# 512 columns in branch A's projection with output banks of their own, and the root's spread as high and low diagonals in tile 1

**Profile.** The page is one execution under the profiler, slowest core; times in us unless marked ns, Lnnn a source line. Parts: engine busy times, 40 slices in busy tenths (PEclk is TensorE's granted clock), DMA queues, the critical chain, the costliest instruction groups (busy, mean ns, idle before and its releaser), DMA issues.

```text
span 389.6 us, 7459 instructions; the slowest of 8 cores (386.5 to 389.6 us)
## 1 busy us (share of the span) xinstructions
PE 380.2 (98%) x2770; PEld 365.0 (94%) x2770; DVE 272.4 (70%) x658; ACT 225.6 (58%) x418; POOL 242.0 (62%) x139
## 2 busy tenths in 40 slices
PE   8899999999999999999999999999999999999993
PEld 7788878999999999999999999999999999999882
DVE  2993674787578857867858777686787676755663
ACT  2861665377358548557547746745764867845432
POOL 1366505566867876776786786796757558676201
PEclk9899999999999999999999999999999999999998
DMA  7977426558546535445545544643644343576512
GB/s 183 323 222 202 161 95 176 171 179 242 181 116 200 173 112 169 160 129 157 162 152 156 172 118 148 193 141 109 178 155 139 109 162 101 173 204 210 181 54 108
DMA packets 25571, 63.09 MB, mean 162 GB/s; under 512 B 2752, under 2 KB 9920, under 8 KB 25536
## 3 DMA queue, kind: packets, MB, share of 16 engines
q1 hardware_dynamic: 23792, 59.74, 50.2%
q10 hardware_dynamic: 1744, 2.89, 2.0%
HBM read 59.21 MB, written 3.41 MB: 161 GB/s over the span
## 4 chain that ended last, share of the span: by engine, by line
PE 93%; DMA 2%; issue 2%; DVE 1%; ACT 1%; SPq 0%; POOLq 0%; POOL 0%; ACTq 0%
PE pg L1257 67%; PE pg L1265 6%; PE pg L1306 4%; PE pa L1372 3%; PE pO L1397 3%; PE pa L1382 3%; DMA work<-xt 2%; PE pa L1265 1%; PE pC L1265 1%; PE pa L1306 1%; PE pa L1257 1%; DVE work L1214 0%; PE pO L1275 0%; ACT work L847 0%; PE pO L1274 0%
## 5 line engine op out<-in xcount | busy, mean ns | idle before, releaser
L513 POOL TENSOR_TENSOR ws<-raw,ws 128x1024 fp32r<-128x1024 f32 x81 | 199.5, 2470 | 106.7 <-ACT ws L593 106.6
L1257 PE MATMUL pg<-h,ws 128*128 128x256 f32 (+2 forms) x1920 | 247.3, 288 | 0.0
L1257 PEld LDWEIGHTS pg<-h,ws 128*128 128x128 f32 x1920 | 242.6, 190 | 0.1
L593 ACT ACTIVATE ws<-raw 128x1024 fp32r<-128x1024 f32 x94 | 98.4, 1052 | 16.1 <-PE pa L1275 6.3
L906 DVE SCALAR_TENSOR_TENSOR pC<-work,pC 128x256 f32<-128x256 f32 x224 | 94.8, 481 | 0.7
L664 ACT ACTIVATE work<-work 128x216 f32<-128x216 f32 (+1 forms) x32 | 16.1, 504 | 16.6 <-DVE work L964 16.6
L1306 PE MATMUL pg<-ws,xg 128*128 128x512 f32 x72 | 21.8, 413 | 1.9 <-DVE xg L876 1.9
L1265 PE MATMUL pg<-ws,h 128*128 128x512 f32 x96 | 21.9, 389 | 0.0
L1265 PEld LDWEIGHTS pg<-ws,h 128*128 128x128 f32 x96 | 18.0, 188 | 3.7
L1257 PE MATMUL pg<-xg,ws 128*128 128x256 f32 x168 | 21.4, 284 | 0.0
L1257 PEld LDWEIGHTS pg<-xg,ws 128*128 128x128 f32 x168 | 20.6, 192 | 0.1
(11 more groups left out here) (164 smaller groups left out, 425.8 us busy)
## 6 DMA issues: line engine op xcount, KB each, us to landing
raw<-w SPq DMA_DIRECT2D x94, 512.0 KB, 3.8
work<-v_d SPq DMA_DIRECT2D x48, 60.0 KB
v_d<-work ACTq DMA_DIRECT2D x8, 256.0 KB, 2.4
work<-xt SPq DMA_DIRECT2D x7, 288.0 KB, 8.6
work<-et SPq DMA_DIRECT2D x8, 180.0 KB, 4.1
raw<-w SPq DMA_DIRECT2D x4, 256.0 KB, 6.8
work<-xo SPq DMA_DIRECT2D x1, 1024.0 KB, 8.6
work<-fg SPq DMA_DIRECT2D x1, 512.0 KB, 5.3
```

The source lines that it names most:

```text
L513: nc.gpsimd.tensor_tensor(ws[:, p % NS, 1, :], raw[:, p % NS, :], ws[:, p % NS, 0, :].bitcast(F32), ALU.subtract).then_inc(w_lo[p % NS], 1)
L593: nc.scalar.activation(ws[:, p % NS, 0, :], raw[:, p % NS, :], ACT.Copy).then_inc(w_hi, 1)
L1257: mm = nc.tensor.matmul(out, ws[:, p % NS, wpart, k * P:(k + 1) * P], src[:, k, xpart, cols], start=(k == 0 and xpart == 1), stop=(k == KT ...
```

**Timings so far.**

| what | value |
|---|---|
| timed runs | 389.74 and 407.41 us, median 398.58 |
| profiled execution | 391.4 us |
| its span on the slowest core | 389.6 us (all cores 386.5 to 389.6) |
| mean granted TensorE clock, slowest core | 0.992 |
| TensorE matmul busy | 380.2 us, 98% |
| VectorE, ScalarE, GpSimd busy | 272.4, 225.6, 242.0 us |
| share of the chain that ended last | TensorE 93% |

**Task.**

```python
def _layer(x, norm_g, w_in, b_gate, dw_w, dw_b, ln_g, ln_b, w_pw_a, rpb, w_o_b, w_out):
    h = _rmsnorm(x, norm_g)
    proj = h @ w_in                      # 1024 -> 9 x 1024
    a_val, a_glu, z_a, q, k, v, z_b, g_logits = jnp.split(proj, ...)
    y_a = (_conv_module(a_val, a_glu, dw_w, dw_b, ln_g, ln_b) * jax.nn.silu(z_a)) @ w_pw_a
    attn = _neighbourhood_attention(q, k, v, rpb)      # 16 heads of 64, windows of 8 x 16
    y_b = (attn * jax.nn.silu(z_b)) @ w_o_b
    gates = jax.nn.sigmoid(g_logits + b_gate)
    g_a, g_b = gates[..., :D_MODEL], gates[..., D_MODEL:]
    merged = g_a * y_a + g_b * y_b
    return x + merged @ w_out
...
# after the one layer: _rmsnorm(x, final_g)
```

**Patch.** There are two parts. In branch A's projection, a matmul with the high weights takes the high and low columns of `ta` together, 512 wide, so that the low half's result lands in the right half of the bank; the matmul with the low weights stays 256 wide. ScalarE then copies the right half to `low_a`, VectorE adds it to the left half, and the gate follows. The first half of OUT takes the banks pC and pO, which are no longer counted as taken by TA, and the second half takes the rotating banks. In the other part, the root is split into a high and a low part, each with its own diagonal (in the space of `pt`, not yet in use), and spread by F32R matmuls, two for each half of the columns, in place of one F32 matmul each; they stand in tile 1 of V's second half at k = 1, before in tile 0 at k = 7.

```diff
--- before.py
+++ after.py
@@ -134,6 +134,10 @@
         if group:
             self.done += 1
             self.index[what] = self.done
+
+    def borrow(self, what, bank):
+
+        self.bank[what] = (bank, self.uses[bank])
 
     def rotate(self, what):
         self.take(what, f"pg{self.turn % 3}")
@@ -182,15 +186,18 @@
         p.rotate(("YB", m))
     for what in ("VAR", "RLN"):
         p.rotate_a(what)
-    p.take(("TA", 0), "pC", False)
-    p.take(("TA", 1), "pO", False)
+    p.borrow(("TA", 0), "pC")
+    p.borrow(("TA", 1), "pO")
     p.rotate_a(("TA", 2))
     p.rotate_a(("TA", 3))
     for m in range(KT):
         p.rotate(("YA", m))
     for half in range(2):
         for t in range(2):
-            p.rotate(("OUT", half, t))
+            if half:
+                p.rotate(("OUT", half, t))
+            else:
+                p.take(("OUT", half, t), ("pC", "pO")[t])
     return p
 
 
@@ -294,7 +301,11 @@
         vb_at = at[0]
 
         vb = take(2 * 2 * CHUNKS * P).rearrange("p (b j g d) -> p b j g d", b=2, j=2, g=CHUNKS)
-        diag = work[:, vb_at:vb_at + TT * P]
+
+        ptf = pt[:].rearrange("p g h s j q -> p (g h s j q)")
+        diag_hi, diag_lo = ptf[:, 0:TT * P], ptf[:, TT * P:2 * TT * P]
+        rs_hi, ones_r = ptf[:, 2 * TT * P:2 * TT * P + TT], ptf[:, 2 * TT * P + 8:2 * TT * P + 8 + P]
+        rs_lo = work[:, vb_at:vb_at + TT]
         rbs = work[:, vb_at + TT * P:vb_at + TT * P + KV]
         m1 = work[:, t_at:t_at + KT * OWN].rearrange("p (k t) -> p k t", k=KT)
         sq = work[:, ln_at:ln_at + KT * OWN].rearrange("p (k t) -> p k t", k=KT)
@@ -302,6 +313,7 @@
         res = work[:, k_at:k_at + 2 * D].rearrange("p (t d) -> p t d", t=2)
         sqj = work[:, c_at:c_at + CH]
         squares = work[:, c_at + CH:c_at + CH + CH // 2]
+        low_a = work[:, c_at + 2 * CH:c_at + 3 * CH].rearrange("p (b t) -> p b t", b=2)
 
         assert ln_at + (KT + 2) * OWN <= bt_end and at[0] <= 21820
 
@@ -342,7 +354,8 @@
         ya_ok, mt_ok, mg_hi = (sem(n) for n in ("ya_ok", "mt_ok", "mg_hi"))
         fg_ok, wgt_ok, osq_ok, oms_ok, ors_ok, y_ok, y0_ok = (sem(n) for n in (
             "fg_ok", "wgt_ok", "osq_ok", "oms_ok", "ors_ok", "y_ok", "y0_ok"))
-        res_ok, osq_own = sem("res_ok"), sem("osq_own")
+        res_ok, osq_own, low_ok, whole_ok = sem("res_ok"), sem("osq_own"), sem("low_ok"), sem("whole_ok")
+        rs_ok, ones_ok = sem("rs_ok"), sem("ones_ok")
 
         def rows_of(t):
             return min(P, KV - t * P)
@@ -542,6 +555,7 @@
             nc.gpsimd.memset(ones, 1.0).then_inc(const_ok, 1)
             nc.gpsimd.memset(half, -0.5).then_inc(const_ok, 1)
             nc.gpsimd.memset(ident, 0.0).then_inc(const_ok, 1)
+            nc.gpsimd.memset(ones_r.bitcast(F32), 1.0).then_inc(ones_ok, 1)
             pool.wait_ge(const_ok, 3)
             nc.gpsimd.affine_select(out=ident, in_=ident, compare_op=ALU.not_equal, fill=1.0, base=0,
                                     pattern=[[-1, P]], channel_multiplier=1).then_inc(const_ok, 1)
@@ -830,6 +844,10 @@
             for m in range(KT):
                 p = PIECE[("YA", m)] + LEAD
                 split_hi(p)
+                act.wait_ge(g_done, PLAN.index[("YA", m)])
+                if m >= 2:
+                    act.wait_ge(whole_ok, m - 1)
+                nc.scalar.activation(low_a[:, m % 2, :], bank_of(("YA", m))[:, OWN:2 * OWN], ACT.Copy).then_inc(low_ok, 1)
                 act.wait_ge(mt_ok, m + 1)
                 nc.scalar.activation(mg[:, m, 0, :], bank_of(("YA", m))[:, 0:OWN], ACT.Copy, scale=0.5).then_inc(mg_hi, 1)
             for p in range(PIECE[("YA", KT - 1)] + LEAD + 1, NP_):
@@ -1046,8 +1064,14 @@
             dve.wait_ge(rstd_ok, 1)
             dve.wait_ge(const_ok, 4)
             nc.vector.tensor_scalar(rv, rstd, 0.5, None, ALU.mult).then_inc(rv_ok, 1)
-            nc.vector.tensor_tensor(diag.rearrange("p (t n) -> p t n", n=P), ident.unsqueeze(1).to_broadcast([P, TT, P]),
-                                    rstd.unsqueeze(2).to_broadcast([P, TT, P]), ALU.mult).then_inc(diag_ok, 1)
+            nc.vector.tensor_scalar(rs_hi, rstd, 1.0, None, ALU.mult).then_inc(rs_ok, 1)
+            dve.wait_ge(rs_ok, 1)
+            nc.vector.tensor_tensor(rs_lo, rstd, rs_hi.bitcast(F32), ALU.subtract).then_inc(rs_ok, 1)
+            nc.vector.tensor_tensor(diag_hi.rearrange("p (t n) -> p t n", n=P), ident.unsqueeze(1).to_broadcast([P, TT, P]),
+                                    rs_hi.bitcast(F32).unsqueeze(2).to_broadcast([P, TT, P]), ALU.mult).then_inc(diag_ok, 1)
+            dve.wait_ge(rs_ok, 2)
+            nc.vector.tensor_tensor(diag_lo.rearrange("p (t n) -> p t n", n=P), ident.unsqueeze(1).to_broadcast([P, TT, P]),
+                                    rs_lo.unsqueeze(2).to_broadcast([P, TT, P]), ALU.mult).then_inc(diag_ok, 1)
             dve.wait_ge(par_in, 16)
             nc.vector.tensor_scalar(hb, par[:, :, I_BGA:I_BGB + 1], 0.5, None, ALU.mult).then_inc(hb_ok, 1)
             nc.vector.tensor_scalar(par[:, :, 0:TAPS], par[:, :, 0:TAPS], 0.5, None, ALU.mult).then_inc(dw_ok, 1)
@@ -1180,8 +1204,10 @@
                     layernorm(m)
                 split_lo(PIECE[("YB", m)] + LEAD)
             for m in range(KT):
-                dve.wait_ge(g_done, PLAN.index[("YA", m)])
+                dve.wait_ge(low_ok, m + 1)
                 b = bank_of(("YA", m))[:, 0:OWN]
+                nc.vector.tensor_tensor(b, b, low_a[:, m % 2, :], ALU.add).then_inc(whole_ok, 1)
+                dve.wait_ge(whole_ok, m + 1)
                 nc.vector.scalar_tensor_tensor(b, ga[:, m, :], 1.0, b, ALU.add, ALU.mult).then_inc(ya_ok, 1)
                 dve.wait_ge(ya_ok, m + 1)
                 nc.vector.tensor_tensor(b, m1[:, m, :], b, ALU.add).then_inc(mt_ok, 1)
@@ -1259,6 +1285,23 @@
                 if KT - 1 in ks:
                     mm.then_inc(g_done, 1)
 
+            def wide_group(p, what, src, ready=None, asides=()):
+
+                out, both = bank_of(what), src.rearrange("p k s t -> p k (s t)")
+                claim(what)
+                for k in range(KT):
+                    if ready is not None:
+                        pe.wait_ge(*ready(k))
+                    if (what[1], k) in asides:
+                        asides[what[1], k]()
+                    if k:
+                        nc.tensor.matmul(out[:, 0:OWN], ws[:, p % NS, 1, k * P:(k + 1) * P], src[:, k, 0, :], start=False, stop=False)
+                    mm = nc.tensor.matmul(out[:], ws[:, p % NS, 0, k * P:(k + 1) * P], both[:, k, :], start=(k == 0),
+                                          stop=(k == KT - 1))
+                    if k == 0:
+                        nc.tensor.matmul(out[:, 0:OWN], ws[:, p % NS, 1, 0:P], src[:, 0, 0, :], start=False, stop=False)
+                mm.then_inc(g_done, 1)
+
             def token_products(out, src, k, t0, rows, p, lo_shift=0):
 
                 for xpart, wpart in PASSES:
@@ -1285,6 +1328,7 @@
 
                 nc.tensor.matmul(bank["pO"][:, 0:P], ones, ones, start=True, stop=True)
             pe.wait_ge(const_ok, 4)
+            pe.wait_ge(ones_ok, 1)
             pe.wait_ge(w0_in, 16)
             for _ in range(WARM_ROUNDING):
 
@@ -1338,7 +1382,7 @@
                 if k % 2 and k < KT - 1:
                     mm.then_inc(w_used, 1)
             token_squares()
-            RSTD_AT = 7
+            RSTD_AT = (1, 1)
 
             for tiles in ((0,), (1,), (2,), (3, 4)):
                 for t in tiles:
@@ -1347,13 +1391,15 @@
                     p = VP + k // 2
                     if 0 in tiles and k % 2 == 0:
                         weights(p)
-                    if 0 in tiles and k == RSTD_AT:
-
-                        pe.wait_ge(diag_ok, 1)
+                    if (tiles[0], k) == RSTD_AT:
+
+                        pe.wait_ge(diag_ok, 2)
                         for n in range(2):
                             claim(("RSTD", n))
-                            nc.tensor.matmul(bank_of(("RSTD", n))[:, 0:HALF_KV], ones, diag[:, n * HALF_KV:(n + 1) * HALF_KV],
-                                             start=True, stop=True).then_inc(rb_done, 1)
+                            for part, diag in enumerate((diag_hi, diag_lo)):
+                                mm = nc.tensor.matmul(bank_of(("RSTD", n))[:, 0:HALF_KV], ones_r,
+                                                      diag[:, n * HALF_KV:(n + 1) * HALF_KV], start=(part == 0), stop=(part == 1))
+                            mm.then_inc(rb_done, 1)
                     for t in tiles:
                         if t == TT - 1:
                             mm = half_tile_products(1, k, p)
@@ -1471,7 +1517,7 @@
             for m in range(KT):
                 p = PIECE[("YA", m)]
                 weights(p)
-                tile_group(p, ("YA", m), ta, slice(0, OWN), (lambda k: (ta_lo, k // 2 + 1)) if m == 0 else None)
+                wide_group(p, ("YA", m), ta, (lambda k: (ta_lo, k // 2 + 1)) if m == 0 else None)
```

**Outcome.** New time over old: 1.0023, so close to no change.

In step with the kernel before on the same chips, the changed kernel takes 1.0023 times as long (95% interval 1.0013 to 1.0034), some 0.9 us more. Its median over 43 executions is 407.22 us (390.2 to 436.02), that of the kernel before over 42 is 391.37 us (389.57 to 423.54). Executions of both kernels take either 389 to 393 us, as 23 of the 42 and 21 of the 43 do with medians of 390.01 and 391.01 us, or 406.5 us and more where some cores are granted a lower TensorE clock, so that the two overall medians are not to be compared.

What follows compares the result with a forecast made beforehand. The prediction took TensorE to set the time at both places of the change; 389.7 - 0.8 (wide products) - 0.3 (root's spread) + 1.0 (late OUT weight piece) gave about 389.6 us. Predicted 389.7 us, range 387.6 to 392.8.

Steps and rivals of the forecast that it cites:

- 64 x 12.5 ns, 0.8 us, from the wide products: Branch A's projection (YA): a wide matmul replaces two narrow ones 64 times, 64 x (240 - 227.5), saving 0.8 us.
- the 347.5 of the sum: Branch A's projection: matmul times the prediction used, 227.5 ns for a wide one and 120 ns for a narrow one.
- Four F32R matmuls in place of the F32 passes, 0.3 us: Root's spread in V's second half: four F32 passes delay V by about 0.85 us, four F32R need about 0.53; saves 0.3.
- VectorE's two more products of the diagonal are done before tile 1 asks for them: Root's spread: VectorE's added work on the diagonals is ready in time, with no cost counted.
- The loop takes 3.1 us and lags 2.5 us by the last tile: YA: ScalarE and VectorE's loop from low copy to low copy takes 3.1 us against TensorE's 2.78, lagging some 2.5.
- OUT's third weight piece comes about 1 us late: OUT: this piece, split on VectorE behind YA's last tile, comes about 1 us late; 1.0 us added in the sum.
- OUT's first banks are not tied to the loop: Start of OUT: its first banks do not depend on the YA loop, so no wait was counted there.
- the -0.1 of the sum: Whole kernel: the terms - 0.8 - 0.3 + 1.0 us, taking 389.7 to about 389.6 us, no change.

**Why the prediction was right in its mechanism and wrong in its time.**

**The main cause.** The change takes 0.56 to 0.67 us off branch A's projection (YA) and 0.45 us off the root's spread, and gives back more than that: 0.85 to 1.2 us in the output projection (OUT), up to 0.5 us behind it, and on some cores up to 0.7 us in the head. What is given back in OUT comes from the work on a YA tile: ScalarE and VectorE need 3.04 us for one (3.27 where VectorE also splits weights) and TensorE only 2.8, so the weight pieces that they split for OUT come late. With the order of two ScalarE instructions changed, so that the weight split of 1.05 us leaves this loop, TensorE's wait was gone and OUT took 21.92 us, against 22.80 to 23.17. The cores at full clock then had a mean span of 386.54 us, those of the kernel before 387.28 beside them.

**"64 x 12.5 ns, 0.8 us, from the wide products": right in the trace, a little large.** From A's first product to OUT's first it is 298.01 to 298.12 us in place of 298.67, and YA itself takes 22.37 us (336.96 to 359.33) where the pace before gave 23.04. A wide and a narrow product together take 349.5 ns, not the 347.5 of the sum. The Trainium skill, Perfetto Trace Analysis, Matmuls, says that larger matmuls are more efficient than smaller ones; the trace agrees, by 10 ns for a pair.

**"Four F32R matmuls in place of the F32 passes, 0.3 us": right in kind, larger in size.** Token squares to A's first product fell from 27.65 to 27.20 us where nothing else was late. With the spread alone changed, the kernel took 0.9982 times the time before (0.9973 to 0.9992). The prediction charged the old spread 0.85 us and the new one 0.53. The new one takes 0.52 (40.58 to 41.10), so the old one had cost 0.52 + 0.45, or 0.97. The trace before had this figure, if the next row is read with it:

```profile
42.40 11.04 PE L1265 MATMUL pg<-ws,xg 128*128 128x512 f32 x48
```

From the spread's start at 40.74 us to this row it is 1.66 us, and the three V products in between take 0.68 by their pace, which leaves 0.98.

**"VectorE's two more products of the diagonal are done before tile 1 asks for them": wrong on two of eight cores.** On cores 0 and 6 the low diagonal was finished 0.14 to 0.19 us after TensorE was free for the spread, and the head took 27.50 to 27.54 us in place of 27.20.

**A step it did not have: the head became sensitive.** After the token squares, the root's spread now starts 1.4 us later and ends 0.9 us later, and `h` and A's first weight piece come behind it. On core 1 ScalarE then also waited 2.4 us for a store of V, and TensorE waited 0.5 us for that piece: 27.90 us in place of 27.20. Before the change the same store wait was up to 3.1 us, and yet the head took 27.65 us on every core. Four of the eight cores had this piece late; in the traces of the three other kernels with the new spread (the low copy first, the low copy twice, the spread alone) only one of 14 cores at full clock had. How much of the measured 0.9 us comes from the head is therefore open.

**"The loop takes 3.1 us and lags 2.5 us by the last tile": right.** It took 3.04 us, and the last low copy started 2.4 us behind TensorE's last product of YA. VectorE's own weight split of 1.2 us added only 0.23 us to a turn of the loop. A second low copy of 0.39 us, read by nobody, made the kernel 1.0064 times as long as before.

**"OUT's third weight piece comes about 1 us late": right in kind, a little large.** TensorE lost 0.74 us there. "OUT's first banks are not tied to the loop" held as well: with OUT's first half back in YA's banks TensorE waited 0.84 to 1.11 us at OUT's start.

**The step that failed in the sum.** For what the loop costs TensorE the prediction has one term, 1.0 us, and it stops at the third piece. The fourth is late too, it holds its slot in `raw` to 367.74 us on core 1, the last piece's load lands 5.25 us later, and VectorE splits that piece ahead of the output rows. On the two cores where this load is slowest TensorE loses another 0.3 us. VectorE, which before the change was idle for 0.7 us ahead of the last product's sum, comes to it 0.2 to 0.5 us late on four cores. Core 3, with neither this nor the late head, is 0.26 us faster than before, near the -0.1 of the sum; cores 1 and 4, with both, are 1.3 to 1.4 us slower; the mean of the eight is 0.4 us slower. The time is that of the slowest core, and the measured loss, 0.9 us, lies between the mean and the worst. That losses on single cores make up the rest is argued from one profiled execution, and not shown by a run.

**The starting point and the range: the step that put the time outside.** The forecast of 389.7 us was built on the faster of two timed runs (389.74 and 407.41), the sum has no term for a lower granted clock, and the range of 387.6 to 392.8 us leaves out a time such as the other run's. The measured median is 407.22 us, because 22 of 43 executions took that or more. The kernel before has 19 of 42 like that and a median of 391.37 us, so the distance between the two medians is chance: with one more of the 43 executions at the full clock, the median would have been 392.72 us, inside the range. What the change does to the time is the 0.9 us, close to the forecast of no change.

**What to carry to other kernels.**

When a step is moved off the engine that limits, count the whole loop that hands a tile from engine to engine, with everything that stands between in the program order of each, and compare it with the pace of the engine that limits; shares of busy time (58% and 72% here) did not show it. Put work that nobody waits for at once, such as a weight split ahead of its use, behind the instruction that others wait for: here this took TensorE's wait for the third piece away. A lag that grows by 0.3 us a tile shows first where the slack is least, and buffers freed late carry it on: follow it to the end, on every core. And where the times on record lie far apart, as 389.74 and 407.41 us do here, forecast the difference that the change makes apart from the time itself.

**What the runs showed of the hardware that was not expected.**

VectorE's weight split, which takes 1.22 us by itself, takes longer when one of GpSimd's is under way. In the changed kernel GpSimd's ran from 364.91 to 367.74 us:

```profile
365.81 4.14 DVE L880 TENSOR_TENSOR ws<-raw,ws 128x1024 fp32r<-128x1024 f32 x2 [0.34 <-ACT ws L607]
370.37 1.23 DVE L880 TENSOR_TENSOR ws<-raw,ws 128x1024 fp32r<-128x1024 f32 x1 [0.42 <-ACT ws L607]
```

Two splits should end in 2.4 us and end in 4.14; the 1.7 us more is about the 1.9 us that GpSimd still needed. It also goes the other way: GpSimd's split, begun while VectorE's of 364.26 us was under way, took 2.82 us, and the one before it, at 358.84 us, 2.41. The Trainium skill, SBUF — State Buffer, Who interferes with whom, says that a VectorE instruction with two SBUF inputs contends with a GpSimd instruction that reads SBUF, and it calls the port pair that they share an exclusive lock; the trace agrees, with the one that starts later held up both times. VectorE's delay cost nothing here, as TensorE wanted the piece only at 371.10 us.

The length of ScalarE's and VectorE's steps did not change with TensorE's granted clock: the mg copy of 0.39 us and VectorE's 0.43 us are the same in a run of the changed kernel with OUT's first half back in YA's banks, on a core whose granted clock was 0.81 from 338 to 350 us. So a loop that is too slow for TensorE at full clock may keep up with it at a lower one: on the four cores of that run with 0.81 through both stages, TensorE did not wait at OUT's start, and on the other four it waited 0.84 to 1.11 us.
